# Six calls of tile 1's z product moved out of tile 0's attention and query stage, to the products behind it

### What does this kernel compute?

```python
def mixer_inputs(xn, pos, w_in, g_q, w_uq, g_kv, w_uk):
    ...
    c_q, c_kv, k_r, q_b, k_b, v_b, q_i, k_i, w_i = jnp.split(xn @ w_in, cuts, axis=-1)   # "z" in the kernel
    ...
def peer_ffn(x, w_pq, sub_keys, u_emb, v_emb):
    ...
        q = (xc @ w_pq).reshape(c, PEER_HEADS, 2, PEER_HALF)
        s = jnp.einsum('chpd,hpkd->chpk', q, sub_keys).astype(jnp.float32)
        sv, si = lax.top_k(s, PEER_TOPK)
        ...
        eid = jnp.take_along_axis(cid, ci, axis=-1)
        gate = jax.nn.softmax(cv, axis=-1)
        act = jax.nn.gelu(jnp.einsum('chkd,cd->chk', u_emb[eid], xc), approximate=False)
        return jnp.einsum('chk,chkd->cd', (gate * act.astype(jnp.float32)).astype(xc.dtype), v_emb[eid])
...
    hp = hp + mix @ w_out[l]
    hp = peer_block(hp, g_ffn[l], w_pq[l], peer_keys[l], peer_u[l], peer_v[l])
```

### What was edited?

Five call sites, six calls, are taken out of TensorE's program: products 1 to 6 of block 0 and products 0 and 1 of block 1 (eight products of 128x512). The loop behind the first query product does them instead: it now begins block 0 at product 1 (before at 7) and block 1 at product 0 (before at 2). The arithmetic and its order within each block stay as they were, and no other engine's program is touched.

```diff
                 logits(*steps[0])
                 if t == 0:
-                    next_tiles_z(0, 1, 2)
                     logits(*steps[1])
-                    next_tiles_z(0, 2, 5)
                     probs(0, *steps[0])
                     logits(*steps[2])
                     attend(0, *steps[0])
-                    next_tiles_z(0, 5, 6)
                     probs(1, *steps[1])
...
                 full(queries(1, second, 3, 16), ("pq", "b", 0))
-                next_tiles_z(1, 1, 2)
                 scores(1, "b")
...
                     first_turn(1)
-                    next_tiles_z(0, 6, 7)
                     first_turn(0)
-                    next_tiles_z(1, 0, 1)
                     read_done(pe, ("x2", 0, 0))
...
                             z_product_of_sample(q)
-                            next_tiles_z(q, (7, 2, 0, 0)[q], 8)
+                            next_tiles_z(q, (1, 0, 0, 0)[q], 8)
```

### Where does the old version spend its time?

How to read it: one execution, slowest core, us unless ns; L and a number is a source line. 1 busy time by engine, 2 the same in 40 slices (tenths; PEclk the granted TensorE clock), 3 DMA queues, 4 the chain that set the end, 5 groups by cost and what they waited for, 6 DMA issues and landing times.

```text
span 988.0 us, 13730 instructions
## 1 busy us (share of the span) xinstructions
PE 722.6 (73%) x4153; PEld 358.9 (36%) x4153; DVE 691.0 (70%) x1734; ACT 400.2 (41%) x1150; POOL 617.0 (62%) x593
## 2 busy tenths in 40 slices
PE   7989977756887879876459775867686588665444
PEld 3557545412444546544113332323132244221101
DVE  3644938987697644899977698999964355677442
ACT  1252234232665661333334434653456343243322
POOL 0200675777677775476778766767767556767770
PEclk9999998778999999998878979778777789786555
DMA  9963799999999999999999999999999999999996
GB/s 355 290 241 107 276 412 413 409 413 408 411 409 387 393 411 402 390 389 374 356 385 390 407 407 407 407 403 406 409 403 407 413 414 419 410 409 410 405 409 253
DMA packets 122636, 375.96 MB, mean 381 GB/s; under 512 B 16251, under 2 KB 40915, under 8 KB 118724
## 3 DMA queue, kind: packets, MB, share of 16 engines
q0 software_dynamic: 83568, 303.44, 78.0%
q1 hardware_dynamic: 38660, 71.44, 19.7%
q10 hardware_dynamic: 336, 0.22, 0.1%
HBM read 372.86 MB, written 2.50 MB: 380 GB/s over the span
## 4 chain that ended last, share of the span: by engine, by line
DVE 26%; DMA 21%; PE 21%; POOL 18%; issue 8%; SPq 3%; ACT 2%; POOLq 0%; DVEq 0%
PE bank L483 14%; DMA rows<-in_peer_v,eid 11%; POOL rows L2211 8%; DVE rows L1618 6%; PE acc L483 5%; POOL rows L2229 5%; DMA rows<-in_peer_u,eid 4%; DMA more_u<-in_peer_u,eid 2%; DVE ql_t L1957 2%; SPq L2300 2%; DVE small L1956 2%; DMA z<-in_cache_kv 2%; PE bank L486 2%; DVE more_u L1618 1%; POOL x L2229 1%
## 5 line engine op out<-in xcount | busy, mean ns | idle before, releaser
L483 PE MATMUL acc<-rows,spread 128*64 128x512 f32 (+1 forms) x1124 | 331.6, 708 | 142.6 <-DMA rows<-in_peer_v,eid 114.2
L2211 POOL DMA_INDIRECT rows<-in_peer_v,eid x254 | 270.0, 1063 | 101.7 <-issue 70.7
L2229 POOL DMA_INDIRECT rows<-in_peer_u,eid x184 | 193.4, 1051 | 81.2 <-issue 49.3
L483 PEld LDWEIGHTS acc<-rows,spread 128*64 128x64 f32 (+1 forms) x1124 | 84.0, 156 | 312.2 <-issue 237.6
L1618 DVE CUSTOM_DVE_ANT_0 rows<-rows,xr_odd 128x1024 f32<-128x1024 f32 x95 | 116.1, 1222 | 36.6 <-DMA rows<-in_peer_u,eid 35.9
L1618 DVE CUSTOM_DVE_ANT_0 rows<-rows,xr_even 128x1024 f32<-128x1024 f32 x89 | 108.4, 1219 | 40.2 <-DMA rows<-in_peer_u,eid 39.3
L1224 ACT ACTIVATE spread<-wide_consts,wts 128x64 f32<-128x64 f32 (+1 forms) x288 | 83.7, 337 | 4.7
L2229 POOL DMA_INDIRECT first_u<-in_peer_u,eid x37 | 39.0, 1054 | 71.7 <-DVE eid L2043 47.3
L483 PE MATMUL acc<-more_v,spread 128*64 128x512 f32 (+1 forms) x140 | 70.4, 696 | 17.9 <-DMA rows<-in_peer_v,eid 11.4
L1215 ACT ACTIVATE gelus<-dots 128x2 f32<-128x2 f32 x144 | 28.6, 199 | 115.7 <-DVE dots L1618 115.2
L1217 ACT ACTIVATE wts<-gelus,gate 128x1 f32<-128x1 f32 x288 | 69.1, 287 | 4.7
(11 more groups left out here) (302 smaller groups left out, 1209.8 us busy)
## 6 DMA issues: line engine op xcount, KB each, us to landing
wring<-in_w_pq SPq DMA_DIRECT2D x8, 1024.0 KB, 9.6
wring<-in_cache_ckv SPq DMA_DIRECT2D x40, 128.0 KB
rows<-in_w_in SPq DMA_DIRECT2D x2, 2048.0 KB, 14.9
wring<-in_w_pq SPq DMA_DIRECT2D x2, 2048.0 KB
wring<-in_w_out SPq DMA_DIRECT2D x4, 1024.0 KB, 11.0
z<-in_w_pq SPq DMA_DIRECT2D x4, 1024.0 KB, 8.3
wring<-in_cache_kv SPq DMA_DIRECT2D x32, 128.0 KB, 14.0
rows<-in_peer_v,eid POOLq DMA_INDIRECT x254, 12.6
```

The lines of the kernel that those rows point to most:

```text
L483: return T.matmul(o, lhsT=l, rhs=r, start=start, stop=stop, skip_group_check=True)
L2211: nc.gpsimd.indirect_dma_start(out=v_ring[V_PLACE[n]], out_offset=None, in_=inp["peer_v"], in_offset=bass.IndirectOffsetOnAxis(ap=eid[t][: ...
L2229: nc.gpsimd.indirect_dma_start(out=u_ring[U_PLACE[n]], out_offset=None, in_=inp["peer_u"], in_offset=bass.IndirectOffsetOnAxis(ap=eid[t][: ...
```

### How fast was the old version?

| what | before |
|---|---|
| median of 3 runs | 991.99 us (989.71 to 993.39) |
| profiled execution: its own time, its span | 989.9 us, 988.0 us |
| TensorE busy | 722.6 us (73%) |
| VectorE busy | 691.0 us (70%) |
| GpSimd busy | 617.0 us (62%) |
| ScalarE busy | 400.2 us (41%) |
| HBM read and written | 372.86 MB and 2.50 MB, 380 GB/s over the span |

### Did it help?

About level: a run takes 0.47% more time than it did.

The median rose from 992.06 to 996.33 us (12 runs of each). The ratio of the runs is 1.0047, 95% interval 1.0032 to 1.0063, which is about 4.7 us of 992 (the two medians by themselves differ by 4.3 us). The profiled execution has a span of 993.9 us (before 988.0).

What follows compares the result with a forecast made beforehand. The prediction took the kernel as bound by its gathers from about 110 us, with a TensorE and VectorE chain ahead of the first gather. Its terms netted -0.5 to +1.5 us, giving 992.5 us, range 989 to 997.

Steps and rivals of the forecast that it cites:

- the sum behind the forecast: Whole kernel: gains at the first gather against later z work, net -0.5 to +1.5 us.
- Most of the products fill waits: Attention: the eight products, 7 us in all, mostly fill TensorE waits, so removing the three attention calls brings nothing earlier.
- wait of some 4 us near 140 us: TensorE waiting for gathered rows: takes up most of the 5 to 6 us by which expert sums start later.
- About 0.5 us was to be gained at the first gather: Between the turns of x: about 0.4 us gained without the products there, about 0.5 us at the first gather.
- Block 1 of z was to end near 113 us: Query stage: block 1 ends about 1.5 us after u row 6 was issued before (111.74), into a queue with work.
- A slip of 2 us of the gather issued at 157.84 us: VectorE's choice and GpSimd's gather at 157.84 slip by about 2 us, hidden by the full DMA.
- The slower outcome it named: Queue dry at 113 us, 2 us at 157 us and lagging sums add up: 5 to 6 us, 997.5 us; over 0.5% slower 0.09.

### Why was the prediction right in its range and wrong in its sum?

The time, 996.33 us, lies in the forecast range of 989 to 997, 0.67 us from its end, and the change of 0.47% (0.32 to 0.63) is within half a per cent. That was in good part luck: the sum behind the forecast, -0.5 to +1.5 us, was wrong, 4.7 us were measured, and the largest delay at the front stood nowhere in it.

The main cause: the kernel is bound by its gathers from about 110 us on (the DMA share is 1.01 or more in each stretch read from 150 to 900 us), and the change makes the first ones late in two ways that add up. With the five products in attention gone TensorE waits 3.54 us for VectorE, its clock falls from 2.4 to 1.2 GHz until about 77 us, and the first gather goes out at 106.85 instead of 101.98 us (4.87 us). Then GpSimd waits for block 1 of z, which was 10.2 us of work behind the second scores (97.18 to 107.35) and is now 17.0 (101.93 to 118.97), and the gather of u row 6 is 7.57 us late; the last gather of the kernel is 5.57 us late. Each way was also run without the other. Delaying z by repeated work, with attention untouched, left the first gather on time and u row 6 3.03 us late, and cost time clear of the noise (ratio 1.0032, 1.0012 to 1.0051). Leaving the five products out altogether, so that none is moved behind, made the clock fall and the first gather 3.63 us late, at a ratio of 1.0016 (0.9997 to 1.0035), which is not clear of no change. Moving only the calls in attention made the first gather 3.95 us late with hardly a wait of GpSimd for z (1.0030, 1.0010 to 1.0050), but z is done later there as well. So the clock's delay is shown at the first gather, and what it costs at the end is argued from the trace; the cost of the late z is shown by the times. In the trace the clock has the larger part at u row 6, 4.87 of 7.57 us; by the times the two can't be ranked.

Point by point:

- Most of the products fill waits, the prediction said, so that nothing comes earlier there: right for the start of the turns (59.64 against 59.48 us) and wrong as a price. The step that failed is that products in a wait were counted as costing and giving nothing. With them in place the clock was 1.00 from 60 to 78 us in all three kernels that had attention as before, and without them it fell to 0.50 in all three that lacked them. The output products of the first block show the price: 3.78 us for four matmuls that took 1.98 before. The Trainium skill, "TensorE: Matmul & The Clock Gate", section "HAM oscillation — how this bites in real kernels", describes such a case, with a wait for a DMA between groups of matmuls after which the next group runs at the low clock; the trace agrees (clock 0.50 behind the wait of 3.54 us), but in two other kernels here it fell behind shorter waits (below).
- The kernel before had shown that price already, at the very wait of some 4 us near 140 us that the prediction counted as room for the later work. Behind it eight matmuls took 3.41 us, where sixteen of the same form had taken 3.98, and the granted clock was 0.50 from 142 to 144 us:

```profile
132.25 3.98 PE L483 MATMUL acc<-rows,spread 128*64 128x512 f32 x16
...
142.02 3.41 PE L483 MATMUL acc<-rows,spread 128*64 128x512 f32 x8 [3.81 <-DMA rows<-in_peer_v,eid]
```

- About 0.5 us was to be gained at the first gather: where the moved calls stood between the turns of x, 0.3 us were gained (the first query product followed 4.87 us later, when the last turn of probabilities had been 5.17 us later, 78.41 against 73.24). With the query-stage calls alone moved, at full clock, the first gather was 0.14 us earlier. The mechanism was right, the term too large, and the clock outweighed it.
- Block 1 of z was to end near 113 us and u row 6 to go out 1.5 us late, into a queue that has work: this was counted at a full clock, 1.5 us was too little (2.70 in the trace on top of the clock, 3.03 with z delayed alone), and the queue did run short. The DMA share was 0.71 from 120 to 124 us after the change, at 219 GB/s, and 0.74 with z delayed alone. That step failed too.
- A slip of 2 us of the gather issued at 157.84 us was to be hidden by the full DMA: held in kind, not in size. The DMA share was 1.02 from 148 to 156 us, and GpSimd's wait there shrank from 6.40 to 4.82 us, so that the delay, 7.57 us at u row 6, was 6.05 there; only that 1.5 us of it was taken up.
- The slower outcome it named, a queue that runs dry near 113 us and 5 to 6 us in all, came close; of its parts the dry queue was real, and the clock was missing.

Of the 8.2 us by which the DMA moved less between 100 and 150 us, 5.9 are seen at the end of the two profiled executions (spans of 988.0 and 993.9 us), and 4.7 by the timed runs. One pair of executions can be off by about 2 us: with the query-stage calls alone moved the last gather was 1.72 us later at an unchanged time. What gives the rest back beyond the 1.5 us at GpSimd's wait was not isolated.

### What carries over to other kernels?

A piece of work that fills a wait of TensorE is not always free to remove, even when nothing behind the wait starts earlier or later: read the granted clock of the stretch, and ask what the matmuls behind it would cost at half of it. Look for a long wait elsewhere in the same trace: what the clock did behind it is the nearest measurement to go by. In a kernel bound by its transfers, price every delay ahead of the first transfers in full until the trace shows a backlog: here the DMA share was 0.99 in the 4 us in which u row 6 was issued before, and 3 us of delay there still brought it down to 0.74 soon after. When filler is put back to hold the clock, look at the clock in the new trace: here the same fillers at the same places did not hold it.

### What did the runs show of the hardware that was not expected?

The clock did not follow from the length of the last wait alone. With the attention places filled by repeated products TensorE had the same waits as in the kernel before (0.43 and 1.73 us, each 0.78 us later on the time axis); the kernel before kept 1.00, and this one was at 0.50 from about 68 us, right behind the wait of 1.73 us, to 75 us. With one place filled, waits of 0.96 and 1.49 us came ahead of the fall. In all runs where the clock fell it came back, between 74 and 77 us, while TensorE worked without a break on the first output products of tile 0. These are single profiled executions of each kernel; how often the clock falls in others is not known.
